# Prompt attention of a hybrid decoder step: fp32 weights times values with a pair's two heads on different PSUM partitions, and a softplus written with max and a bounded exp

## The edit

The softplus becomes max(z, ln(1 + min(exp z, 2^36))): ScalarE takes exp of z, VectorE a min with 2^36 (`bound`), ScalarE the ln, VectorE the max. The abs is gone. The orders become: ScalarE exp(s), weigh(s-1), ln(s); VectorE sp(s), bound(s+1); TensorE score(s), apply(s-3), carry(s-1). Weights and values are multiplied in fp32, one matmul for each head, unsplit, the second head's outputs on PSUM partitions 64-127; `out` has a buffer for each of two pairs. The splits of weights and values are gone. `t` has three buffers instead of two.

```diff
+MOST = 2.0 ** 36
...
-        NEXT = [[("k", n, h)] for n in range(PARTS) for h in range(2)] + [[("v", n)] for n in range(PARTS)]
-        NEXT[-PARTS].append(("q",))
+        NEXT = [[("k", n, h)] for n in range(PARTS) for h in range(2)] + [[("q",)], [], [], []]
...
-        AT_START = [(0, ("q",)), (0, ("k", 0, 0)), (0, ("k", 0, 1)), (0, ("high", 0, 0)), (0, ("high", 0, 1)),
-                    (0, ("v", 0))]
+        AT_START = [(0, ("q",)), (0, ("k", 0, 0)), (0, ("k", 0, 1)), (0, ("high", 0, 0)), (0, ("high", 0, 1))]
...
             def apply(s):
...
-                pe.wait_ge(a_split, s + 1)
+                pe.wait_ge(weights, s + 1)
                 for h in range(2):
-                    vs = slice(h * SBD, (h + 1) * SBD)
-                    for m, (v_, a_) in enumerate(((v_hi, a_hi), (v_lo, a_hi), (v_hi, a_lo))):
-                        mm = pe.matmul(out[:, h, c:WQ], v_[:, i % 2, kb, vs], a_[:, s % 4, h, c:],
-                                       start=(first and m == 0), stop=(last and m == 2), skip_group_check=True)
+                    half = slice(h * SBD, (h + 1) * SBD)
+                    mm = pe.matmul(out[half, i % 2, c:WQ], v[:, i % 2, kb, half], a[:, s % 4, h, c:],
+                                   start=first, stop=last, skip_group_check=True)
                 mm.then_inc(used, 1)
 
-            for s in range(N + 4):
+            for s in range(N + 3):
                 if s < N:
                     score(s)
-                if s >= 4:
-                    apply(s - 4)
+                if s >= 3:
+                    apply(s - 3)
                 if 1 <= s < N + 1:
                     carry(s - 1)
...
+            def take_logs(s):
+                _, _, c, _, _ = where(s)
+                act.wait_ge(bounded, s + 1)
+                nc.scalar.activation(t[:, s % 3, :, c:], t[:, s % 3, :, c:], ACT.Ln, bias=1.0).then_inc(logs, 1)
+
             for s in range(N + 1):
                 if s < N:
 
                     _, _, c, _, _ = where(s)
-                    t_s = t[:, s % 2, :, c:]
                     act.wait_ge(scores, s + 1)
-                    if s >= 2:
-                        act.wait_ge(plus, s - 1)
-                    nc.scalar.activation(t_s, z[:, s % 3, :, c:WQ], ACT.Abs).then_inc(absolute, 1)
-                    act.wait_ge(absolute, s + 1)
-                    nc.scalar.activation(t_s, t_s, ACT.Exp, scale=-1.0).then_inc(shrunk, 1)
-                    act.wait_ge(shrunk, s + 1)
-                    nc.scalar.activation(t_s, t_s, ACT.Ln, bias=1.0).then_inc(logs, 1)
+                    if s >= 3:
+                        act.wait_ge(plus, s - 2)
+                    nc.scalar.activation(t[:, s % 3, :, c:], z[:, s % 3, :, c:WQ], ACT.Exp).then_inc(grown, 1)
+                if s >= 1:
+                    weigh(s - 1)
+                if s < N:
+                    take_logs(s)
                     for i, what in prepared(s):
                         prepare(i, *what)
-                if s >= 1:
-                    weigh(s - 1)
...
+            def bound(s):
+
                 _, _, c, _, _ = where(s)
-                dve.wait_ge(weights, s + 1)
-                if s >= 4:
-
-                    dve.wait_ge(used, s - 3)
-                dve.tensor_copy(a_hi[:, s % 4, :, c:], a[:, s % 4, :, c:]).then_inc(a_rounded, 1)
-                dve.wait_ge(a_rounded, s + 1)
-                dve.tensor_tensor(a_lo[:, s % 4, :, c:], a[:, s % 4, :, c:], a_hi[:, s % 4, :, c:].bitcast(F32),
-                                  ALU.subtract).then_inc(a_split, 1)
+                dve.wait_ge(grown, s + 1)
+                dve.tensor_scalar(t[:, s % 3, :, c:], t[:, s % 3, :, c:], MOST, None, ALU.min).then_inc(bounded, 1)
...
-                    ins = dve.scalar_tensor_tensor(sp_s, z[:, s % 3, :, c:WQ], 0.0, t[:, s % 2, :, c:], ALU.max, ALU.add)
+                    ins = dve.scalar_tensor_tensor(sp_s, t[:, s % 3, :, c:], 0.0, z[:, s % 3, :, c:WQ], ALU.max, ALU.max)
...
                     ins.then_inc(plus, 1)
+                if s + 1 < N:
+                    bound(s + 1)
+                if s < N:
                     for i, what in prepared(s):
                         prepare(i, *what)
-                if 2 <= s < N + 2:
-                    split_a(s - 2)
+                if s >= NB + 2 and (s - 2) % NB == 0:
+                    gate_pair((s - 2) // NB - 1)
```

More of the change, by code:

```diff
@@ L610, in prompt_attention @@
         k_raw = st.sb("k_raw", [P, 2, SEQ])
-        v_raw = st.sb("v_raw", [P, NB, P])
-        gate = st.sb("gate", [SBD, 2, 2, WQ])
+        v = st.sb("v", [P, 2, NB, P])
+        gate = st.sb("gate", [P, 2, WQ])
         k_pair = st.sb("k_pair", [P, 4, SEQ], F32R)
@@ L616, in prompt_attention @@
         q_low = st.sb("q_low", [DB, 4, WQ], F32R)
-        v_hi, v_lo = (st.sb(s, [P, 2, NB, P], F32R) for s in ("v_hi", "v_lo"))
         bias, bias_lo, bias_pair = (st.sb(s, [DB, SBH]) for s in ("bias", "bias_lo", "bias_pair"))
@@ L622, in prompt_attention @@
         minus = st.sb("minus", [P, P])
-        t, sp, acc, a = (st.sb(s, [P, n, 2, WQ]) for s, n in (("t", 2), ("sp", 3), ("acc", 3), ("a", 4)))
-        a_hi, a_lo = (st.sb(s, [P, 4, 2, WQ], F32R) for s in ("a_hi", "a_lo"))
-        o = st.sb("o", [SBD, 2, 2, WQ])
+        t, sp, acc, a = (st.sb(s, [P, n, 2, WQ]) for s, n in (("t", 3), ("sp", 3), ("acc", 3), ("a", 4)))
+        o = st.sb("o", [P, 2, WQ])
         z = st.psum("z", [P, 3, 2, 512])
-        out = st.psum("out", [SBD, 2, 512])
+        out = st.psum("out", [P, 2, 512])
         bias_in, const_set = st.sem("bias_in"), st.sem("const_set")
-        q_in, k_first_in, k_in, v_in = (st.sem(s) for s in ("q_in", "k_first_in", "k_in", "v_in"))
+        q_in, k_first_in, k_in = (st.sem(s) for s in ("q_in", "k_first_in", "k_in"))
+        v_in = [st.sem(f"v_in{b}") for b in range(2)]
         gate_in = [st.sem(f"gate_in{b}") for b in range(2)]
[L631 to L634, removed]
+        q_rounded, k_rounded, k_high_set = (st.sem(s) for s in ("q_rounded", "k_rounded", "k_high_set"))
+        q_split, k_split = (st.sem(s) for s in ("q_split", "k_split"))
+        scores, grown, bounded, logs = (st.sem(s) for s in ("scores", "grown", "bounded", "logs"))
         plus, summed, carried, weights = (st.sem(s) for s in ("plus", "summed", "carried", "weights"))
-        a_rounded, a_split, used, gated = (st.sem(s) for s in ("a_rounded", "a_split", "used", "gated"))
+        used, gated = (st.sem(s) for s in ("used", "gated"))
         stored = [st.sem(f"stored{b}") for b in range(2)]
@@ L653, in prompt_attention @@
         columns = lambda n: slice((PARTS - 1 - n) * SEQ // PARTS, (PARTS - n) * SEQ // PARTS)
-        blocks = lambda n: slice((PARTS - 1 - n) * NB // PARTS, (PARTS - n) * NB // PARTS)
         new_part = lambda s: (s % (NB // PARTS) == 0, s % NB // (NB // PARTS))
@@ L661, in prepared @@
             if i == 0 and at + 1 < PARTS:
-                return [(0, ("k", at + 1, 0)), (0, ("k", at + 1, 1)), (0, ("v", at + 1))]
+                return [(0, ("k", at + 1, 0)), (0, ("k", at + 1, 1))]
             return [(i + 1, what) for what in NEXT[at - FIRST_NEXT]] if i + 1 < NPAIR and at >= FIRST_NEXT else []
@@ L700, in load @@
                         sync.dma_start(bias[SBD + row:SBD + row + 1], bias_dram).then_inc(bias_in, 16)
[L701 to L704, removed]
+                if i >= 2:
+                    sync.wait_ge(used, (i - 1) * NB)
+                sync.dma_start(v[:, i % 2], vb_dram[0:SEQ, i * P:(i + 1) * P].rearrange("(b k) d -> k b d", k=P)
+                               ).then_inc(v_in[i % 2], 16)
             def load_gates(i):
-                sync.dma_start(gate[:, i % 2], pair_rows(win_dram[Z0 * P:], i)[:, :, 0:WQ]).then_inc(gate_in[i % 2], 16)
+                sync.dma_start(gate[:, i % 2], win_dram[(Z0 + i) * P:(Z0 + i + 1) * P, 0:WQ]).then_inc(gate_in[i % 2], 16)
             for i in range(2):
@@ L715, in _ @@
                 sync.wait_ge(gated, i + 1)
-                sync.dma_start(pair_rows(mix, i)[:, :, 0:WQ], o[:, i % 2]).then_inc(stored[i % 2], 16)
+                sync.dma_start(mix[i * P:(i + 1) * P, 0:WQ], o[:, i % 2]).then_inc(stored[i % 2], 16)
                 if i + 2 < NPAIR:
@@ L792, in apply @@
                 first, last = s % NB == 0, s % NB == NB - 1
[L793 to L798, removed]
-                pe.wait_ge(a_split, s + 1)
+                if first:
+                    pe.wait_ge(v_in[i % 2], i // 2 * 16 + 16)
+                if first and i >= 2:
+                    pe.wait_ge(gated, i - 1)
+                pe.wait_ge(weights, s + 1)
                 for h in range(2):
-                    vs = slice(h * SBD, (h + 1) * SBD)
-                    for m, (v_, a_) in enumerate(((v_hi, a_hi), (v_lo, a_hi), (v_hi, a_lo))):
-                        mm = pe.matmul(out[:, h, c:WQ], v_[:, i % 2, kb, vs], a_[:, s % 4, h, c:],
-                                       start=(first and m == 0), stop=(last and m == 2), skip_group_check=True)
```

(30 more changed lines are left out.)

## What the kernel has to compute

```python
def stick_breaking_attention(q, k, v, bias, q_offset):
    """z_ts = q_t.k_s/sqrt(D) + b_h, A[t,s] = sigmoid(z_ts) * prod_{s<j<t} (1 - sigmoid(z_tj)), s < t strictly;
    out_t = sum_s A[t,s] v_s."""
    ...
        z = jnp.einsum('nqhd,nshd->nhqs', q_blk, kf) * scale + bf
        mask = key_pos[None, :] < q_pos[:, None]
        log_1m = jnp.where(mask, jax.nn.log_sigmoid(-z), 0.0)
        log_rest = lax.cumsum(log_1m, axis=3, reverse=True) - log_1m
        a = jnp.where(mask, jnp.exp(jax.nn.log_sigmoid(z) + log_rest), 0.0)
        return jnp.einsum('nhqs,nshd->nqhd', a, vf)
```

## The kernel as it stood

| | |
|---|---|
| median of 3 runs | 1400.3 us (1394.16 to 1472.96) |
| profiled execution, its own time | 1394.16 us |
| its span on the slowest core (6) | 1392.4 us; the 8 cores 1368.5 to 1392.4 us |
| mean granted TensorE clock, core 6 | 0.926 |
| busy share of the span | PE 81%, PEld 71%, DVE 54%, ACT 44%, POOL 25% |
| exps of weights, first and last start | 556.6 and 782.5 us |
| products with the values, first start, and last gating | 564.6 and 785.4 us |

### Its profile

The page is one execution under the profiler, slowest core; times in us unless marked ns, Lnnn a source line. Parts: engine busy times, 40 slices in busy tenths (PEclk is TensorE's granted clock), DMA queues, the critical chain, the costliest instruction groups (busy, mean ns, idle before and its releaser), DMA issues. The chain is left out here.

```text
span 1392.4 us, 18947 instructions; the slowest of 8 cores (1368.5 to 1392.4 us)
## 1 busy us (share of the span) xinstructions
PE 1124.0 (81%) x7057; PEld 993.0 (71%) x7057; DVE 748.0 (54%) x1349; ACT 611.4 (44%) x1106; POOL 344.0 (25%) x317
## 2 busy tenths in 40 slices
PE   0999799969999971789889659974736999289997
PEld 0999799869989861677779514334736888289996
DVE  4883111315554553799999616653462544156763
ACT  3442111314554463678777425533333544244443
POOL 3440000021211102556554358802013500000000
PEclk9999899989999995899999879996977999699999
DMA  6451121520211106440400297912632431464450
GB/s 148 101 144 49 61 91 57 194 87 20 91 61 70 61 6 163 103 99 12 104 1 5 49 329 243 302 60 45 134 90 82 113 93 24 122 216 142 166 178 33
DMA packets 124689, 144.38 MB, mean 104 GB/s; under 512 B 38822, under 2 KB 99750, under 8 KB 122294
## 3 DMA queue, kind: packets, MB, share of 16 engines
q1 hardware_dynamic: 112404, 97.46, 25.6%
q0 software_dynamic: 9216, 33.56, 7.4%
q10 hardware_dynamic: 2978, 12.16, 2.6%
HBM read 118.05 MB, written 25.09 MB: 103 GB/s over the span
## 5 line engine op out<-in xcount | busy, mean ns | idle before, releaser
L273 PE MATMUL projg_acc<-xh,projg_w_hi 128*128 128x412 f32 (+2 forms) x352 | 124.2, 353 | 10.9 <-POOL projg_w_lo L307 10.9
L274 PE MATMUL projg_acc<-xl,projg_w_hi 128*128 128x412 f32 (+2 forms) x352 | 122.1, 347 | 0.0
L275 PE MATMUL projg_acc<-xh,projg_w_lo 128*128 128x412 f32 (+2 forms) x352 | 122.0, 347 | 0.0
L736 POOL TENSOR_TENSOR pattn_acc<-pattn_acc,pattn_sp 128x528 f32<-128x528 f32 (+2 forms) x60 | 96.5, 1608 | 90.2 <-DVE pattn_sp L945 85.4
L307 POOL TENSOR_TENSOR projg_w_lo<-projg_w_raw,projg_w_hi 128x1024 fp32r<-128x1024 f32 x12 | 37.8, 3156 | 326.4 <-ACT projg_w_hi L303 326.4
L273 PE MATMUL proj_acc<-xh,proj_w_hi 128*128 128x412 f32 (+2 forms) x256 | 85.6, 335 | 13.2 <-DVE proj_w_lo L307 13.2
L1052 POOL DMA_INDIRECT sattn_kvp<-in_pool,sattn_index x64 | 78.8, 1231 | 44.4 <-issue 18.9
L779 PE MATMUL pattn_z<-pattn_sp,consts 128*128 128x264 f32 (+2 forms) x256 | 79.8, 394 | 8.4 <-DVE pattn_sp L948 8.4
L275 PE MATMUL proj_acc<-xh,proj_w_lo 128*128 128x412 f32 (+2 forms) x256 | 85.3, 333 | 0.0
L274 PE MATMUL proj_acc<-xl,proj_w_hi 128*128 128x412 f32 (+2 forms) x256 | 85.3, 333 | 0.0
L273 PE MATMUL finish_acc<-finish_xn_hi,finish_w_hi 128*128 128x272 f32 x256 | 74.9, 293 | 4.9 <-DVE finish_xn_lo L2109 4.9
(11 more groups left out here) (336 smaller groups left out, 3183.7 us busy)
## 6 DMA issues: line engine op xcount, KB each, us to landing
finish_w_raw<-in_w_finish SPq DMA_DIRECT2D x48, 512.0 KB, 3.8
tmp_gdn_kv<-projg_y ACTq DMA_DIRECT2D x8, 1028.0 KB, 5.3
proj_w_raw<-in_w_proj SPq DMA_DIRECT2D x16, 512.0 KB, 5.3
gdn_kv<-tmp_gdn_kv SPq DMA_DIRECT2D x16, 512.0 KB
rows_x<-in_x SPq DMA_DIRECT2D x15, 512.0 KB, 4.8
projg_w_raw<-in_w_gdn SPq DMA_DIRECT2D x12, 512.0 KB, 3.8
pattn_k_raw<-out_k SPq DMA_DIRECT2D x6, 1024.0 KB
out_vb<-rows_out SPq DMA_DIRECT2D x16, 260.0 KB, 4.9
```

The source lines that it names most:

```text
L273: pe.matmul(out, w_hi(c), x_hi(c), start=(c == 0), stop=False)
L274: pe.matmul(out, w_hi(c), x_lo(c), start=False, stop=False)
L275: mm = pe.matmul(out, w_lo(c), x_hi(c), start=False, stop=(c == KC - 1))
L736: ins = pool.tensor_tensor(acc[:, s % 3, :, d:], acc[:, (s - 1) % 3, :, d:], sp[:, s % 3, :, d:], ALU.add)
```

## Expected

A single-step loop in ScalarE's new order bounds prompt attention: 32 us more over 63 rounds, less 5 at the start and 2 to 3 for the tail, 24 to 25 us more. Predicted 1425 us, 8 in 10 between 1405 and 1446.

## On the chip

New time over old: 1.026, so slower.

The changed kernel takes 1443.5 us, the median of 12 runs (1425.54 to 1508.77), against 1400.3 us before: a ratio of 1.026, 95% interval 1.0205 to 1.0316. It is slower. Medians here are of all runs, but ratios with an interval leave out the runs in a slower state, which takes some executions of either kernel; for the changed kernel that leaves six of the twelve, with a median of 1429.6 us.

A forecast was written before the change was run, and what follows sets the result against it.

The forecast's parts named there:

- The bound before: Prompt attention before the change: VectorE, busy 38.07 of 40 us, holds earlier steps; TensorE, without gaps, late ones at 3.01 us.
- The length of the ring: Prompt attention, changed order on ScalarE: carry, weigh, ln and max close a loop of a single step, 4.1 us a step.
- five pieces: Parts of the 4.1 us loop: carry 2.10, weigh about 0.55, ln with hand-over 0.68, max 0.71, hand-over some 0.07 us.
- The price of the fp32 products: TensorE, weights times values: two fp32 products cost about 1.0 us a step, 0.25 us above the six fp32r ones.
- the other side: Strongest counter-case: faster or more overlapped carry lets TensorE set 3.3 us a step; 63 steps take 208 us, program about 1375.
- The sum for the stage: Prompt attention: 32 us more in the rounds, less savings at start and tail, gives 24 to 25 us more.
- The 63 rounds: Prompt attention, first to last exp of weights: 63 rounds take 258 us where 226 were taken, 32 us more.
- the 226 us: Prompt attention before the change: time from the first exp of weights at 556.6 us to the last at 782.5.
- the start: Start of prompt attention: ScalarE no longer waits 9.00 us for the values; counted as 5 us gained, since other loads arrive then.
- the tail: End of prompt attention: a shorter tail, counted as 2 to 3 us gained.
- the 1425 us forecast: Whole program: predicted time of 1425 us, 8 times in 10 between 1405 and 1446.
- within 2%: Whole program: time within 2% of before, chance 0.50; faster by over 2% had 0.08, slower by over 2% 0.42.

## Review

### Why the prediction was right, and where its terms were off

The change slows the program from 1400.3 to 1443.5 us, and the cause is the order on ScalarE. The exp of the weights of step s-1 was put ahead of the ln of step s. That exp waits for the carry of s-1; ln, max and carry of step s follow it. The chain so closes on itself in one step, and each step must wait for all of it. With the order turned back in the changed kernel, and nothing else, the program took 1377.5 us, 0.978 of the kernel before; with this order alone in the kernel before, it took 1451.1 us, 1.030 (the kernel before had a median of 1418.3 us beside these runs). The step of 4.02 us is there with the order and gone without it.

**The bound before** was said to be VectorE in the earlier steps and TensorE in the late ones. It held: with VectorE rid of the splits and the old softplus kept, nearly all steps run at 3.06 us, with TensorE busy 40.00 of the 40 us from 660 to 700.

**The length of the ring**, the time that a step takes once round through exp of weights, ln, max and carry, was put at 4.1 us from five pieces, and measured 4.02: carry 2.09 us (746.17 to 748.26 us in the changed kernel's trace), exp of weights until ln starts 0.51, ln until max starts 0.67, max until the carry's weight load starts 0.75. Of the ring's instructions only the add of the softplus had become a max: a latency read in a full pipeline stayed valid in a half-empty one. The Trainium skill, PSUM — Partial Sum Buffer, section Engine vs sequencer instructions, says that the queues of ScalarE, VectorE and GpSimd are strictly first in, first out. The trace agrees: ln, whose operand was ready by then (the min had begun 2.7 us earlier, at 742.02 us, and takes 0.43), started only 0.51 us after the exp that waited 2.37 us in front of it.

**The price of the fp32 products** was wrong. It was taken from the carry, 2.10 us for four fp32 products, so about 1.0 us for two, 0.25 us more than the six old ones at 0.74. In the changed kernel with the ln put back in front, the two take 0.59 us from start to start (0.67 us with the modelled end of their records). That fits the products of the two heads running beside each other, with outputs on the two halves of the PSUM partitions: with both on one half, in two banks, they take 1.03 us from start to start (1.10 us). The error cost nothing here, as TensorE had slack in a 4.02 us step. But the prediction also gave the other side, a kernel in which TensorE sets the pace: a step of 3.3 us, and a program of 1375 us, 0.982 of the kernel before. With ln in front, a step of TensorE is 3.06 us, and the program came out near to that all the same, at 0.978. In the stage its 63 intervals took 212.0 us, where 208 were given: what the shorter step gains is lost again in the wait for the next pair's keys (13.44 us in one interval) and in the steps that split keys, up to 3.4 us each. The Trainium skill, TensorEngine Tiling (Array Packing), section Tiling Modes, lists 128x64 as two tiles and says that different tiles can run weight loads and matmuls in parallel: by that rule the two heads overlap, and 0.59 against 1.03 us agrees.

**The sum for the stage** was 24 to 25 us and is 31.5 us. The 63 rounds were put at 258 us and took 267.1, though a round at 4.02 us instead of 4.1 took 5 us off. Three things were left out. One step waits for the keys of the next pair; it took 10.28 us, 6.3 more than a free one. The kernel before had that wait as well, but it was in the 226 us that were compared and not in the 4.1 us a round. And three of the first five intervals took 5.87, 6.15 and 6.00 us instead of 4.02, 6 us together. Their granted clock was 0.54, 0.74 and 0.50, against 0.96 in the one of 4.02 us between them and 1.00 later; the third of them follows the wait for keys, in which TensorE stood idle for 7.29 us, and its carry took 3.92 us (573.82 to 577.74 us) instead of 2.09, which is nearly all that this interval has more. In the other two, splits of keys fall between as well, and their share is not told apart. The first steps of the later pairs add under 2 us. Against that the start gave back 8.2 us, where 5 were counted (first score product to first exp of weights, 13.6 to 5.4 us), and the tail 1.5, where 2 to 3 were.

So errors of both signs met in the sum: a round a little shorter and a start that gave back more than was counted hid some 7 of the 14 us that were left out; that the sum came within 7 us of the stage is in part luck.

**The program** lost 43 us by the medians and 2.6% by the ratio, which is some 36 us of 1400; the stage explains 31.5 to 32.9 us on each of the eight cores. Of the 18.5 us between the 1425 us forecast and the median, the stage's own excess is some 7. Most of the others lie between runs of one kernel: the six runs that the ratio is formed from have a median of 1429.6 us. In the profiled execution, of 1445.6 us, the slowest core took 491.5 us from its last gating to the start of the final stage's main products, the other seven 454.8 to 470.9; before, all eight took 451.0 to 468.7. The excess is in the attention stage that follows (`sattn`): from its first score product to its last that core took 147.6 us, the other seven 105.4 to 124.0, and in the profiles of the kernel before and of the four experiments no core took more than 125.9. It is one core in one execution, and no run shows that the change adds to it; what made it slow is open.

So the chance given to a loss over 2%, 0.42, was low for a mechanism that was read right, and "within 2%", the outcome given most at 0.50, did not come; the weight that went to "within 2%" came from the terms at the start and the tail, all counted as gains, with the key wait not counted at all.

### What to carry to other kernels

When an engine's program is re-ordered, follow each semaphore round until it returns to the same instruction, and count how many steps the ring spans: its length over that number is a floor that no freed engine can lower. An in-order engine adds links that no data dependence shows; here one exchanged pair of ScalarE instructions turned a change worth 2% less time (ratio 0.978, 0.9639 to 0.9916) into one that cost 2.6% more. When a long chain is put in place of several short ones, compare it with the whole stage, single waits included, and not with an average step.

### What the hardware showed that was not expected

Two fp32 matmuls with 64 columns of weights each, 264 moving columns, take 0.59 us from start to start (0.67 us by their records) when their outputs go to PSUM partitions 0-63 and 64-127 of one bank, and 1.03 us (1.10) when both go to 0-63, in two banks, at a granted clock of 1.00 (2.4 GHz). In this kernel that is 3.06 against 3.51 us a step, and 29 us of the program, of which 9.5 us lie at the pair boundaries and come with the single output buffer. Either way something is lost around the pair: at 740 us of the kernel with the ln in front they start 0.22 us after the last score product, where the fp32r products before the change started 0.13 us after it (at 762.25), and the carry's second product starts 0.55 us after its first, not 0.44. So the step of TensorE came to 3.06 us against 3.01, though the two take 0.15 us less than the six did (0.59 against 0.73 to 0.74). With the heads on one half and that one buffer, the new products and the repaired order gained nothing (0.999 of the kernel before).

The min on VectorE took 0.43 us where it started ahead of GpSimd's sum (at 742.02 and 742.18 us of the changed kernel), and 1.20 us where it started while the sum ran (at 642.76 and 642.36 us with the ln in front).
